# Order of copies, dots and last chunks in a SwiGLU feed-forward on one core

**Profile.** One profiled execution on the slowest core, in us unless ns is written; L12 is line 12 of the kernel. 1 busy time (PEld: TensorE's weight loads), 2 busy tenths in 40 slices (PEclk: granted clock), 3 DMA queues, 4 the chain that ended last, 5 costly groups with the idle time before them and its releaser, 6 DMA issues.

```text
span 2813.5 us, 40450 instructions
## 1 busy us (share of the span) xinstructions
PE 2711.2 (96%) x15679; PEld 2544.5 (90%) x15679; DVE 1917.3 (68%) x3239; ACT 1182.7 (42%) x2080; POOL 263.1 (9%) x279
## 2 busy tenths in 40 slices
PE   7999999999988899999999999999999998999999
PEld 5999999989978789999999999999989987888887
DVE  6887878854577668877778578787775587533333
ACT  4242424343488642424243434243443487422222
POOL 1000000040334210000000100000011334000000
PEclk9999999999999999999999999999999999999999
DMA  6334343322100323343433223333323102233333
GB/s 237 113 105 139 98 135 102 113 71 67 32 14 12 81 77 118 102 136 100 133 105 114 82 77 105 120 107 111 100 82 90 33 14 55 87 100 93 101 93 97
DMA packets 306922, 263.95 MB, mean 94 GB/s; under 512 B 12142, under 2 KB 284948, under 8 KB 305712
## 3 DMA queue, kind: packets, MB, share of 16 engines
q1 hardware_dynamic: 305200, 256.86, 30.3%
q10 hardware_dynamic: 896, 4.46, 0.4%
q0 software_dynamic: 640, 0.09, 0.0%
HBM read 255.08 MB, written 2.10 MB: 91 GB/s over the span
## 4 chain that ended last, share of the span: by engine, by line
PE 85%; DVE 5%; ACT 4%; issue 2%; POOL 0%; DMA 0%; SPq 0%; DVEq 0%; POOLq 0%; ACTq 0%
PE pair L496 14%; PE pair L488 14%; PE pair L489 14%; PE pair L1153 8%; PE pair L1155 7%; PE pair L1154 7%; PE pmid L2599 2%; PE pair L1796 2%; PE pair L1798 2%; PE pair L1797 2%; PE psum L1153 1%; PE psum L1154 1%; PE psum L1155 1%; PE pair L751 1%; PE pair L753 1%
## 5 line engine op out<-in xcount | busy, mean ns | idle before, releaser
L488 PE MATMUL pair<-s_six,d_tile 128*128 128x384 f32 x984 | 330.3, 336 | 6.8 <-DVE s_six L1413 3.7
L488 PE MATMUL pair<-h_lo,w_hi 128*128 128x512 f32 (+2 forms) x928 | 329.7, 360 | 0.8 <-ACT sg L1574 0.5
L489 PE MATMUL pair<-s_six,d_tile 128*128 128x384 f32 x984 | 328.8, 334 | 0.0
L489 PE MATMUL pair<-h_hi,w_hi 128*128 128x512 f32 (+2 forms) x928 | 328.5, 360 | 0.0
L1044 DVE SCALAR_TENSOR_TENSOR pmid<-mod_raw,cs_rows 128x1024 f32<-128x1024 f32 x256 | 314.1, 1227 | 4.4
L1611 DVE SCALAR_TENSOR_TENSOR xT<-pair,mv,xT 128x384 f32<-128x384 f32 (+5 forms) x312 | 143.4, 510 | 237.4 <-PE pair L496 233.2
L1325 ACT ACTIVATE p_hi<-p_raw 128x512 fp32r<-128x512 f32 x270 | 168.9, 629 | 191.3 <-DVE p_raw L1355 94.6
L1153 PE MATMUL pair<-t_lo,p_hi 128*128 128x384 f32 x648 | 217.8, 336 | 10.1 <-ACT sg L1370 8.9
L464 DVE TENSOR_TENSOR w_lo<-w_raw,w_hi 128x1024 fp32r<-128x1024 f32 (+1 forms) x114 | 140.4, 1231 | 113.4 <-ACT w_hi L457 112.2
L1155 PE MATMUL pair<-t_hi,p_lo 128*128 128x384 f32 x648 | 216.6, 334 | 0.0
L1154 PE MATMUL pair<-t_hi,p_hi 128*128 128x384 f32 x648 | 216.5, 334 | 0.0
(11 more groups left out here) (377 smaller groups left out, 6460.3 us busy)
## 6 DMA issues: line engine op xcount, KB each, us to landing
mod_raw<-in_w_mod_rows SPq DMA_DIRECT2D x128, 512.0 KB, 3.6
p_raw<-in_w_ffn_gate SPq DMA_DIRECT2D x27, 1024.0 KB, 5.4
p_raw<-in_w_ffn_up SPq DMA_DIRECT2D x27, 1024.0 KB, 5.7
d_raw<-in_w_ffn_down SPq DMA_DIRECT2D x72, 384.0 KB, 3.5
w_raw<-in_w_ffn_gate SPq DMA_DIRECT2D x34, 512.0 KB, 3.8
w_raw<-in_w_ffn_up SPq DMA_DIRECT2D x34, 512.0 KB, 3.8
w_raw<-in_w_in SPq DMA_DIRECT2D x32, 512.0 KB, 3.9
w_raw<-in_w_ffn_down SPq DMA_DIRECT2D x16, 512.0 KB, 4.0
```

The lines of the kernel that those rows point to most:

```text
L488: eng.matmul(dst, wh, rl, start=k == 0, stop=False)
L489: eng.matmul(dst, wh, rh, start=False, stop=False)
```

**Timings so far.**

| quantity | before |
|---|---|
| time, median of 3 runs | 2814.63 us (2813.55 to 2815.05) |
| time of the profiled execution | 2815.28 us |
| span of the profiled execution | 2813.5 us |
| PE busy (matmuls) | 2711.2 us, 96% |
| DVE busy | 1917.3 us, 68% |
| ACT busy | 1182.7 us, 42% |
| chain that ended last, by engine | PE 85%, DVE 5%, ACT 4%, issue 2% |
| granted PE clock, mean | 0.993 |

**Task.**

```python
def swiglu(h, w_gate, w_up, w_down):
    return (jax.nn.silu(h @ w_gate) * (h @ w_up)) @ w_down        # D_FF = 2816
...
    for l in range(DEPTH):                                        # DEPTH = 2
        mx = (jax.nn.silu(c) @ w_mod[l] + b_mod[l]).reshape(B, N_MOD, 1, D)
        x = x + 0.5 * mx[:, 2] * swiglu(modulate(rms_norm(x), mx[:, 0], mx[:, 1]),
                                        w_ffn_gate[l, 0], w_ffn_up[l, 0], w_ffn_down[l, 0])
...
        x = x + 0.5 * mx[:, 8] * swiglu(modulate(rms_norm(x), mx[:, 6], mx[:, 7]),
                                        w_ffn_gate[l, 1], w_ffn_up[l, 1], w_ffn_down[l, 1])
```

**Modification.** Three things change. The copies of gate products 0, 1 and 2 of a pair each wait only for the multiplication of the previous pair that reads the quadrant they overwrite; before, copy 0 waited for all four multiplications (product 6's silu, which writes the fourth quadrant, now waits for all four). In the up group, the dots of place 1 stand behind multiplication 6 and the first split of s_six instead of ahead of multiplication 6; in the last pair the two dots of place 1 move behind the last split of s_six, as a new place 3. The first down product of a stage (d = 0, feed-forwards 0 to 2) takes its last chunk after the low products of the other chunks.

```diff
--- before.py
+++ after.py
@@ -219,7 +219,7 @@
 
 START_MOD = 2 * KD
 MOD_GROUP = 4
-PAIR_PLACES = [(p, up, h) for p in range(3) for up in range(2) for h in range(2)] + [(2, 1, 2)]
+PAIR_PLACES = [(p, up, h) for p in range(3) for up in range(2) for h in range(2) if (p, up, h) != (2, 1, 1)] + [(2, 1, 2), (2, 1, 3)]
 
 
 def _dot_plan():
@@ -227,7 +227,7 @@
     up = {("up", 0, i, h): 2 for i in range(4) for h in range(2)}
     six = lambda s, more: {("pair", s) + at: 1 + (at in more) for at in PAIR_PLACES}
     down = lambda s, counts: {("down", s, d): n for d, n in enumerate(counts)}
-    full, part = ((1, 1, 1), (2, 1, 1), (2, 1, 2)), ()
+    full, part = ((1, 1, 1), (2, 1, 2), (2, 1, 3)), ()
     plan = [{**up, **six(1, full), **six(2, full), **six(3, full),
              **down(1, (2, 2, 2, 2, 2, 1, 0)), **down(2, (2, 2, 2, 2, 2, 1, 0)), **down(3, (2, 2, 2, 2, 2))} for _ in range(2)]
     plan.append({**six(1, part), **six(2, part), **six(3, part),
@@ -238,7 +238,7 @@
 DOT_PLAN = _dot_plan()
 DOT_ORDER = [("up", 0, i, h) for i in range(4) for h in range(2)]
 for _s in range(1, 4):
-    DOT_ORDER += [("pair", _s, p, up, h) for p in range(3) for up in range(2) for h in (2, 0, 1)]
+    DOT_ORDER += [("pair", _s, p, up, h) for p in range(3) for up in range(2) for h in (2, 0, 1, 3)]
     DOT_ORDER += [("down", _s, d) for d in range(KD)]
 
 
@@ -473,27 +473,28 @@
 
             products(eng, [(t, o, lhs)], chunks, rhs, cols, None, at)
 
-        def products(eng, outs, chunks, rhs, cols, before_chunk=None, at=lambda a: a):
+        def products(eng, outs, chunks, rhs, cols, before_chunk=None, at=lambda a: a, late=0):
 
             for t, o, lhs in outs:
                 if t is not None:
                     eng.wait_ge(w_hi_done, t.n(1))
                 eng.wait_ge(acc_free[o.odd], o.half())
-                for k in range(chunks):
-                    if before_chunk:
-                        before_chunk(k)
-                    wh = lhs(k)[0]
-                    for a, b in cols:
-                        (rh, rl), dst = rhs(k, a, b), pair[o.odd][0:wh.shape[-1], at(a):at(a) + b - a]
-                        eng.matmul(dst, wh, rl, start=k == 0, stop=False)
-                        eng.matmul(dst, wh, rh, start=False, stop=False)
-                if t is not None:
-                    eng.wait_ge(w_lo_done, t.n(1))
-                for k in range(chunks):
-                    wl = lhs(k)[1]
-                    for a, b in cols:
-                        rh, dst = rhs(k, a, b)[0], pair[o.odd][0:wl.shape[-1], at(a):at(a) + b - a]
-                        last = eng.matmul(dst, wl, rh, start=False, stop=k == chunks - 1)
+                for turn in (range(chunks - late), range(chunks - late, chunks)):
+                    for k in turn:
+                        if before_chunk:
+                            before_chunk(k)
+                        wh = lhs(k)[0]
+                        for a, b in cols:
+                            (rh, rl), dst = rhs(k, a, b), pair[o.odd][0:wh.shape[-1], at(a):at(a) + b - a]
+                            eng.matmul(dst, wh, rl, start=k == 0, stop=False)
+                            eng.matmul(dst, wh, rh, start=False, stop=False)
+                    if t is not None and 0 in turn:
+                        eng.wait_ge(w_lo_done, t.n(1))
+                    for k in turn:
+                        wl = lhs(k)[1]
+                        for a, b in cols:
+                            rh, dst = rhs(k, a, b)[0], pair[o.odd][0:wl.shape[-1], at(a):at(a) + b - a]
+                            last = eng.matmul(dst, wl, rh, start=False, stop=k == chunks - 1)
                 last.then_inc(acc_done, 1)
 
         def wtile(t, per=P):
@@ -1179,7 +1180,8 @@
                         eng.wait_ge(g_silu, 2 * (group(inst, s, st["pairs"], 0)))
                     if st["pairs"] and d == 1:
                         eng.wait_ge(g_mul, 2 * (group(inst, s, st["pairs"], 0)))
-                    products(eng, [(t, o, down_lhs(inst, s, d))], st["chunks"], s_moving, cols, split if d == 0 else None, at)
+                    products(eng, [(t, o, down_lhs(inst, s, d))], st["chunks"], s_moving, cols, split if d == 0 else None, at,
+                             late=1 if d == 0 and inst < 3 else 0)
                     if final and d:
                         out_turn(eng, d - 1)
                 if crossing:
@@ -1291,7 +1293,7 @@
                 for d in range(2):
                     if inst < 3:
                         if st["pairs"]:
-                            for h in ((2,), (0, 1))[d]:
+                            for h in ((2,), (0, 3))[d]:
                                 mod_loads(eng, inst, "pair", s, 2, 1, h)
                         else:
                             mod_loads(eng, inst, "up", s, st["n"] - 1, d)
@@ -1365,8 +1367,8 @@
 
             g = group(inst, s, p, up)
             eng.wait_ge(g_prod, 7 * g + j + 1)
-            if not up and j == 0 and g >= 2:
-                eng.wait_ge(g_mul, 4 * (g // 2))
+            if not up and g >= 2:
+                eng.wait_ge(g_mul, 4 * (g // 2) - 3 + j)
             eng.activation(pair_into(inst, s, p, up, *PLACE_OF[j]), product_bank(up, j), ACT.Copy).then_inc(g_copied, 1)
 
         def pair_comb(eng, inst, s, p, up, j):
@@ -1381,6 +1383,8 @@
             g = group(inst, s, p, 0)
             if j == 6:
                 eng.wait_ge(g_prod, 7 * g + 7)
+                if g >= 2:
+                    eng.wait_ge(g_mul, 4 * (g // 2))
                 eng.activation(sg[:, 1, 0:TOK // 2], product_bank(0, 6), ACT.Silu).then_inc(g_silu, 1)
                 return
             eng.wait_ge(g_comb, 3 * g + j - 2)
@@ -1531,14 +1535,17 @@
                     if up:
                         pair_mul(eng, inst, s, p, 4)
                         pair_mul(eng, inst, s, p, 5)
-                    mod_dots(eng, inst, *at, up, 1)
+                    if not up:
+                        mod_dots(eng, inst, *at, up, 1)
                     if following:
                         pair_lo(eng, inst, s, *following, 4)
                         pair_lo(eng, inst, s, *following, 5)
                     if up:
                         pair_mul(eng, inst, s, p, 6)
                         pair_s_lo(eng, inst, s, p, 0)
+                        mod_dots(eng, inst, *at, up, 1)
             pair_s_lo(eng, inst, s, last, 1)
+            mod_dots(eng, inst, "pair", s, last, 1, 3)
 
         def next_hi(eng, inst, s, c, done):
```

**Estimate beforehand.** PE, busy 96% of the span, was taken to set the end, so only its waits could be won: 5.1 (product 2) + 7.8 (ends of pairs) + 2.5 (stage 0) = 15.4 us, to 2799 us, range 2793 to 2806.

**Effect.** New time over old: 0.9923, so faster.

| quantity | before | after |
|---|---|---|
| time, median | 2814.09 us (2812.31 to 2815.05, 4 runs) | 2791.91 us (2790.95 to 2794.22, 4 runs) |
| ratio, 95% interval | | 0.9923 (0.9906 to 0.9940) |
| time and span of the profiled execution | 2815.28, 2813.5 us | 2790.95, 2789.1 us |
| PE busy | 2711.2 us, 96% | 2700.2 us, 97% |
| DVE busy, ACT busy | 1917.3, 1182.7 us | 1916.3, 1183.9 us |

DVE and ACT are as busy as before; the span lost idle time of PE and some of its busy time.

What follows compares the result with a forecast made beforehand.

Steps and rivals of the forecast that it cites:

- The mechanism: Whole kernel: PE sets the end, busy for 96% of the span, so only its waits can be won.
- the stalls at product 2 of a gate group: Feed-forwards 0 and 1, six waits for copy 0, about 1.6 us each: gone; about 0.85 us each stay won, 5.1 us.
- Stage 0: First down product waiting for the last splits of s_six, 3 times: low products of three chunks cover it, 2.5 us won.
- The new wait at product 4: Gate group after two dots: ACT's copy 2 still ends late behind a weight split, so 0.7 to 0.8 us come back.
- The ends of the pairs: First down product after pairs, waiting for s_six splits: both chunks come in time, six times 1.3 us, 7.8 us won.
- The slower outcome: All 18 changes of pair: displaced dots delay the following sums by 1.4 us, costing 25 against about 20 won; 2819 us.

**Why the prediction was wrong in its size.**

The kernel became faster because multiplication 6 of a pair, and the splits of s_six behind it, no longer stand on DVE behind one or two dots of 1.4 us each; TensorE had waited for them. (Multiplication 6 is the last of a pair's four; ACT's copy 0 of the next pair waited for it, and TensorE's product 2 reuses the bank that this copy empties.) Shown by the run with the dots moved alone: 2794.2 us against 2812.3, 18.1 us faster, where the whole change measured 22.2 and 18.5 us in two comparisons.

- *The mechanism was right.* TensorE sets the end, with 97% of the span busy after the change, and idle time that it lost came off the end: TensorE's start-to-start distances at the changed places give 19.6 us, which lies between the two measurements.
- *The step that failed was the list of stalls.* The prediction took the stalls at product 2 of a gate group from the list of waits, which has 6 of them (8.9 us). There were 18, one at every change of pair behind which a dot stood. The other 12 cost 0.35 us each, 4.2 us in all, and were in no term of the sum. They were overlooked because the record of a matmul lasts 0.33 us while the next starts after 0.17: a gap of 0.44 us looks almost filled. The weight loads, whose records are 0.19 us long, listed 18 waits on that line. The Trainium skill (Perfetto Trace Analysis, "Identifying the Most-Contended Engine") says that the busy share of matmuls is no good measure of how close TensorE is to its roofline, and takes the busy share of the weight loads, among others, in its place. The two shares were 96% and 90% in this trace before; of lists of waits the page says nothing, and that the weight loads' waits show stalls which the matmuls' leave out, 18 against 6, is what this trace adds.
- *Stage 0 was undersized.* The forecast took the listed wait of 2.5 us; the distances give 3.1. A wait is listed only from the end of the 0.33 us record, 0.16 us after the next matmul could have started, and the distance behind a stall is about 0.1 us longer here; 0.07 us a time come back later.
- *What the failed step explains.* With the measured sizes the forecast's sum is 4.6 (product 2 with two dots, less the new wait) + 7.7 + 3.1, and 4.2 for the 12 stalls left out: 19.6 us instead of 15.4. From 2814.1 that gives 2794.5 us, which is inside the stated range of 2793 to 2806, as is the second measurement of 2793.6. The first, 2791.9, is lower by another 2.6 us that lie outside the changed places (last point of this list).
- *The new wait at product 4 was forecast, and came,* at 0.96 us a time instead of 0.7 to 0.8 (0.15 us pass from the copy's end at 352.75 to the matmul at 352.90, and the restart costs 0.08 us). It is ACT's order: with copy 2 issued ahead of the weight split that waits for DVE's sum, this wait was gone and the kernel took 2789.3 us instead of 2793.6.
- *The ends of the pairs were right:* 7.8 us forecast, 7.7 by the distances. Moving the dots alone wins them whole; taking the last chunk late alone wins 2.2 of them. In the combined change the late chunk is needed only in stage 0.
- *The slower outcome did not come.* The displaced dots would have had to delay the next group's sums at all 18 changes of pair; the sums cost TensorE time only at the 6 with two dots, at product 4, 5.7 us in all, and as much (5.8) with the dots left in place and the copies alone changed, so their new place is not the cause.
- *The copies' own waits are not needed.* The prediction put the end of the stalls at product 2 down to them. Alone they won 9.5 us; but with the dots moved and the last chunk late, putting the old wait back left every distance at the changed places as it was (2795.0 us, against 2791.9 and 2793.6 for the changed kernel). Two cures of one stall do not add: the three parts alone won 9.5, 18.1 and 6.3 us, 33.9 together, where the whole change won 22.2 and 18.5.
- *What is left over is the clock.* Of the 24.4 us between the two profiles (2813.5 to 2789.1), 4.8 are not at changed places. In the second mixer, which the change does not touch, the granted clock was 0.74 before and 0.91 after in 17 us from the same matmul on, and two neighbouring matmuls stood 0.32 and 0.18 us apart. That agrees with the two levels of 1.2 and 2.4 GHz that the Trainium skill gives (TensorE: Matmul & The Clock Gate, "What's actually happening"). About half of the 4.8 us (2.3) lies in that stretch, and nearly all the rest between 2070 and 2120 us of the kernel before, where the granted clock was 0.86 and 0.89 in two windows before and 1.00 in both after. Seven profiles of kernels with parts of the change or all of it were shorter than the one before by 0.3 to 4.9 us behind the last changed place, in no relation to the part, and four runs of the changed kernel alone spread from 2790.5 us (mean granted clock 0.995) to 2796.7 (0.992). So this belongs to the single run. Of the measured 22.2 us, 2.6 are more than the changed places give; that these are of the same kind is an estimate from these profiles.

**What to carry to other kernels.**

Where records of matmuls overlap, price stalls by the distance from one start to the next, or by the weight loads' waits, and not by the listed waits of the matmuls alone: short stalls that repeat are missing there. When an engine waits for another, ask what stands in that engine's fixed order ahead of the instruction waited for; moving filler work behind it can cure the stall without touching the wait, and two cures of one stall are worth one. After a stall is gone, look for the next thing that the same late engine owes, here ACT's copy behind a split that needs DVE's sum.

**What the runs showed of the hardware.**

- After a stall, TensorE's first matmul is followed at 0.25 us instead of 0.17 (in the kernel after 352.90 to the next at 353.15; 0.28 at the stalls of stage 0 before), so each stall costs about 0.1 us more than the wait itself. Why was not tried.
- In the second mixer the clock that a run is granted over the same instructions varies from run to run (0.74 and 0.91 in 17 us of two profiles): behind the last changed place seven profiles differed by up to 4.6 us (0.3 to 4.9 shorter than the one before), more than the last chunk's change was worth in stage 0 (3.1 us). For parts worth 0.1% the distances at the changed places were a sharper measure than the times.
